# One-pass variance with a pivot, and modulation tiles one by one with a lead of two chunks, in a hybrid attention layer

## The chip, the cores and the metric

The kernel runs on the 8 cores of one Trainium2 chip. Each core computes 128 of the 1024 rows of the output and gets all of x, turned so that its own rows stand last, and all of the weights. The metric is the device time in microseconds of the slowest core. Engines are called by name: TensorE (PE in the profile), VectorE (DVE), ScalarE (ACT), GpSimd (POOL); SP is the queue that issues most transfers.

## The reference

One decoder layer, cut to what the change touches: the modulation vectors come from a product of c with a large matrix, x is normalised over its 2048 channels, and the modulated h is multiplied with the input weights.

```
ada = c @ w_ada[l] + b_ada[l]                 # (1, 3 x 2048)
shift, scale, gate = jnp.split(ada, 3, axis=-1)
mu  = mean(x); var = mean(square(x - mu))      # over the channels
h   = (x - mu) * rsqrt(var + 1e-5) * (1 + scale) + shift
proj = h @ w_in[l]                             # q, k, v, forget logits, gates ...
```

Behind it stand the forgetting attention (8 heads), the sliding-window attention, gates, branch and output products, and a last layer norm. None of these is changed.

## The kernel before, in words

Every fp32 product is made of three passes on high and low parts (`hi*hi`, `hi*lo`, `lo*hi`): ScalarE rounds a tile to its high part, VectorE subtracts to get the low part, TensorE multiplies. The channels lie on the partitions, in KD = 16 rows of 128 channels; the 1024 tokens lie along the free dimension.

The opening has these stages.

- SP issues, in order, small inputs, x in 8 pairs of rows (1 MB each, L529), the first four modulation tiles (2 MB each, `load_ada`, L513) and three weight half chunks (`load_start`, L520: `w_start_a`, 384 KB, and `w_start_b`, 256 KB). The later loads follow a sorted list: a weight half chunk waits until VectorE has split the one that had its slot (3 slots), a modulation tile until TensorE has summed the one that had its slot (4 slots, `ADA_SLOT`).
- Mean: TensorE sums x over the channels with a matrix of ones as rows land (L1300). ScalarE copies the parts, TensorE spreads the mean over the partitions (L1305).
- Variance: VectorE subtracts the mean from each row (L920), ScalarE squares (L660), TensorE sums (L1311). The first four modulation tiles (`ADA_EARLY`) are summed between these and after them (L1269), and folded together (L1281). The inverse deviation is made of eight columns and spread (L1325).
- Chunks k = 0 to 15. VectorE: `scaled(k + 1)` (L944, x times deviation times scale into a buffer of two), `h_lo` of row k (L952), low part of `w_start_a` (L956) and of `w_start_b` (L959), and last the modulation add of tile k + 4 (L964). ScalarE: `h_hi` (L675), splits (L633, L641) and the copy of a tile's rows (L648) between the two splits. TensorE: 12 products for K and V (L1251), 3 for the first half of Q (L1242 to L1244), the sum of modulation tile k + `ADA_LEAD` = k + 5 (L1269, 32 matmuls), 3 for the second half of Q, 2 for the forget logits (L1336), the fold of tile k + 5 (L1290). The sum of a tile waits for the add of the tile before it, as both use one bank.
- After chunk 15 TensorE runs the forget logits' second half (L1336, 32 matmuls) and then a scheduled list of weight pieces (K and V units of the other heads, own-token products) with attention between them. GpSimd loads the gate bias and the key mask (L588, L590) once all 32 half chunks have been used.

`fold` reduces the four 32-row groups of a sum to one column for each half of the tile: 4 short matmuls. `own(...)` makes an engine wait for its own instruction.

Of the kernel before, what the change touches and what calls it, by code (L numbers as in the profile page):

```python
# [8 lines left out]
ALU = mybir.AluOpType  # L9
# [47 lines left out]
ADA_EARLY = 4  # L57
ADA_LEAD = 5

ADA_SLOT = [k % 4 if k < 12 else (0, 1, 3, 0)[k - 12] for k in range(KD)]  # L60
# [195 lines left out]
def build(nc):  # L256
# [22 lines left out]
    with ctx:  # L279
# [23 lines left out]
        var8 = sb("var8", [P, 8])  # L303
        std8 = sb("std8", [P, 8])
# [76 lines left out]
        with ExitStack() as s:  # L381
# [33 lines left out]
        early_rows = [work[:, 0, HALF:], work[:, 1, HALF:]]  # L415
# [9 lines left out]
        names = """ones_ready ident_ready mask_ready pick_ready sel_ready mean_summed part_copied mean_ready centered squared sq_summed  # L425
            var_summed var_ready std_ready r_small r_spread r_ready t_ready h_hi_ready h_lo_ready ada_summed early_copied early_folded
            early_mod row_copied row_folded row_mod flw_ready
# [40 lines left out]

        def mod_wait(eng, k):

            if k < ADA_EARLY:
                eng.wait_ge(S["early_mod"], 1)
            else:
                eng.wait_ge(S["row_mod"], k - ADA_EARLY + 1)

# [30 lines left out]
        with nc.Block() as block:  # L506
            @block.sync
            def _(sp):
# [28 lines left out]
                free += [(ADA_BEFORE[k] - ADA_LEAD + 0.6, load_ada, k) for k in range(4, KD)]  # L537
# [3 lines left out]
                sp.wait_ge(S["row_folded"], KD - ADA_EARLY)  # L541
# [25 lines left out]
            def _(pool):  # L567
# [14 lines left out]
                for g in range(4):  # L582
# [5 lines left out]
                pool.dma_start(spare[0:FOX_HEADS, :], b_gate.rearrange("o (j n) -> (o j) n", j=FOX_HEADS)  # L588
                               ).then_inc(L["gate_bias"], 16)
                pool.dma_start(fg_e[:], key_valid.broadcast_to([FOX_HEADS, SEQ])).then_inc(L["valid"], 16)  # L590

# [19 lines left out]
            def _(act):  # L611
# [31 lines left out]
                def row_copy(k):  # L643

                    act.wait_ge(S["ada_summed"], k + 1)
                    if k >= ADA_EARLY + 2:
                        act.wait_ge(S["row_folded"], k - ADA_EARLY - 1)
                    nc.scalar.copy(ada_row[k % 2], T[:, 0:2 * P]).then_inc(S["row_copied"], 1)  # L648
# [4 lines left out]
                act.wait_ge(S["mean_summed"], 1)  # L653
                nc.scalar.copy(mean_part, U[:, 0, :]).then_inc(S["part_copied"], 1)
                for k in range(KD):
                    act.wait_ge(S["centered"], k + 1)
# [4 lines left out]
                act.wait_ge(S["ada_summed"], 2)  # L661
                nc.scalar.copy(early_rows[0], T[:]).then_inc(S["early_copied"], 1)
                act.wait_ge(S["var_ready"], 1)
                nc.scalar.activation(std8[:], var8[:], ACT.Sqrt).then_inc(S["std_ready"], 1)
                act.wait_ge(S["ada_summed"], 4)
                nc.scalar.copy(early_rows[1], W0[:]).then_inc(S["early_copied"], 1)
                act.wait_ge(S["r_spread"], 1)
                nc.scalar.copy(stat_b[:, 0:HALF], U[:, 0, :]).then_inc(S["r_ready"], 1)
                for k in range(KD):
                    if k == 8:  # L670
                        act.wait_ge(S["ada_summed"], 11)
                    if k == 12:
                        act.wait_ge(S["ada_summed"], 15)
# [4 lines left out]
                    if k + ADA_EARLY < KD:  # L678
                        row_copy(k + ADA_EARLY)
# [180 lines left out]

                for p in range(AHEAD):
                    split_hi(p)
# [22 lines left out]
            def _(dve):  # L885
# [39 lines left out]
                ts(var8[:], SB[:, 1, 0:8], LN_EPS, None, ALU.add).then_inc(S["var_ready"], 1)  # L925
# [8 lines left out]
                dve.wait_ge(S["early_folded"], 1)  # L934
# [298 lines left out]
            def _(pe):  # L1233
# [24 lines left out]
                def ada(k):  # L1258
# [4 lines left out]
                    elif k > ADA_EARLY:  # L1263
                        pe.wait_ge(S["row_mod"], k - ADA_EARLY)
# [357 lines left out]
```

## Time and profile before

| | us |
|---|---|
| median of 3 runs | 980.08 |
| lowest, highest | 977.42, 980.42 |
| the profiled execution | 975.42 |
| its span (slowest core, core 0) | 973.6 |
| spans of the 8 cores | 958.1 to 973.6 |

| engine | busy us | share of the span |
|---|---|---|
| PE, matmul | 857.1 | 88% |
| PE, weight load | 658.1 | 68% |
| DVE | 526.1 | 54% |
| ACT | 413.8 | 42% |
| POOL | 94.8 | 10% |

The chain of work that ended last has PE for 64% of the span, DMA for 13%, DVE for 7% and ACT for 5%. Shares of busy time are averages over stages; the opening is the first fifth of the span. Times in the views are microseconds from the span's start; PEclk is the granted TensorE clock as a share of 2.4 GHz.

### The profile page before, as it was taken

Reading aid. Unit: us, or ns where it says so; the run is one execution under the profiler, and the core shown is the slowest. Engines: PE = TensorE matmul, PEld = TensorE weight load, DVE = VectorE, ACT = ScalarE, POOL = GpSimd, SP = SyncE. Lnnn points to the kernel's source line nnn. Section 1 sums busy time; section 2 is a strip of 40 time slices with the busy share of each in tenths; the row PEclk is TensorE's granted clock in tenths of the full one; section 3 lists DMA queues with packets and bytes.
Section 4 is the critical chain, followed back from the end, with each engine's and each line's share of the span. In section 5 each row is a group of like instructions: output and inputs, shape, how many; then the busy total and the mean of one; then the engine's idle time right before and its main releaser. Section 6 shows DMA issues by size and latency. Waiting matters only on the chain.

```text
span 973.6 us, 13971 instructions; the slowest of 8 cores (958.1 to 973.6 us)
## 1 busy us (share of the span) xinstructions
PE 857.1 (88%) x4300; PEld 658.1 (68%) x4300; DVE 526.1 (54%) x744; ACT 413.8 (42%) x687; POOL 94.8 (10%) x86
## 2 busy tenths in 40 slices
PE   3795898998899999999999999999996788986792
PEld 0253566776687877888887877888874676764562
DVE  0352444738545545534554644334435774787895
ACT  0251333533544333323333524444346565654771
POOL 1000000000000000000000000000012231443460
PEclk9998799999899999999999999999999887999997
DMA  8999987432345665645565664344459664799971
GB/s 229 337 323 330 297 274 255 121 121 97 113 139 160 207 198 177 205 144 167 169 209 181 194 196 151 109 141 130 134 157 322 240 207 137 215 325 306 319 276 44
DMA packets 57672, 196.09 MB, mean 201 GB/s; under 512 B 6256, under 2 KB 6904, under 8 KB 55296
## 3 DMA queue, kind: packets, MB, share of 16 engines
q1 hardware_dynamic: 50656, 181.52, 58.6%
q10 hardware_dynamic: 6880, 13.63, 4.2%
q8 instruction: 37, 0.61, 0.3%
q14 instruction: 35, 0.29, 0.1%
q0 software_dynamic: 64, 0.04, 0.0%
HBM read 188.88 MB, written 6.29 MB: 200 GB/s over the span
## 4 chain that ended last, share of the span: by engine, by line
PE 64%; DMA 13%; DVE 7%; ACT 5%; issue 5%; SPq 3%; ACTq 1%; DVEq 0%; POOL 0%; POOLq 0%
PE units L1251 33%; DMA w_raw<-w_start_b 6%; PE own_bank L1242 5%; PE own_bank L1244 5%; PE own_bank L1243 5%; DMA late_f<-w_main 5%; DMA x_raw<-x_turned 2%; PE turn_bank L1269 2%; DVE w_lo L898 2%; SPq L560 2%; PE units L1311 1%; ACT w_hi L625 1%; PE units L1242 1%; PE units L1244 1%; PE units L1243 1%
## 5 line engine op out<-in xcount | busy, mean ns | idle before, releaser
L898 DVE TENSOR_TENSOR w_lo<-w_raw,w_hi 128x512 fp32r<-128x512 f32 x247 | 169.6, 708 | 229.9 <-ACT w_hi L625 229.2
L625 ACT CAST w_hi<-w_raw 128x512 fp32r<-128x512 f32 x259 | 154.7, 621 | 235.2 <-PE units L1251 170.1
L1251 PE MATMUL units<-h_hi,w_hi 128*128 128x512 f32 x512 | 163.2, 400 | 1.1 <-DVE w_lo L956 0.7
L1251 PE MATMUL units<-h_lo,w_hi 128*128 128x512 f32 x512 | 160.8, 396 | 0.0
L1251 PE MATMUL units<-h_hi,w_lo 128*128 128x512 f32 x512 | 160.6, 395 | 0.0
L1251 PEld LDWEIGHTS units<-h_hi,w_lo 128*128 128x128 f32 x512 | 97.1, 190 | 22.0
L1251 PEld LDWEIGHTS units<-h_lo,w_hi 128*128 128x128 f32 x512 | 96.9, 189 | 21.9
L1251 PEld LDWEIGHTS units<-h_hi,w_hi 128*128 128x128 f32 x512 | 93.7, 190 | 21.4 <-issue 2.9
L1242 PE MATMUL own_bank<-w_hi,h_hi 128*128 128x512 f32 (+1 forms) x237 | 94.7, 399 | 10.3 <-DVE w_lo L898 7.1
L1243 PE MATMUL own_bank<-w_lo,h_hi 128*128 128x512 f32 (+1 forms) x237 | 91.0, 384 | 0.0
L1244 PE MATMUL own_bank<-w_hi,h_lo 128*128 128x512 f32 (+1 forms) x237 | 91.0, 384 | 0.0
L898 DVE TENSOR_TENSOR late_r<-late_f,late_r 128x512 fp32r<-128x512 f32 x58 | 53.3, 947 | 20.6 <-ACT late_r L625 19.7
L1242 PEld LDWEIGHTS own_bank<-w_hi,h_hi 128*128 128x128 f32 x237 | 45.5, 192 | 22.6 <-issue 14.3
L625 ACT CAST late_r<-late_f 128x512 fp32r<-128x512 f32 x72 | 42.0, 620 | 29.4 <-PE own_bank L1244 10.9
L1243 PEld LDWEIGHTS own_bank<-w_lo,h_hi 128*128 128x128 f32 x237 | 45.4, 192 | 9.3 <-issue 1.0
L1244 PEld LDWEIGHTS own_bank<-w_hi,h_lo 128*128 128x128 f32 x237 | 45.2, 191 | 9.5
L594 POOL MEMSET late_r<- 128x1024 f32 x1 | 1.0, 964 | 518.9 <-PE units L1251 518.9
L1079 DVE SCALAR_TENSOR_TENSOR gate_acc<-w_raw,c_sb,gate_acc 128x512 f32<-128x512 f32 x60 | 44.9, 748 | 6.8 <-DMA w_raw<-w_main 3.6
L607 POOL TENSOR_TENSOR w_lo<-late_f,w_hi 128x512 fp32r<-128x512 f32 x29 | 41.5, 1431 | 62.0 <-ACT w_hi L625 62.0
L959 DVE TENSOR_TENSOR w_lo<-w_raw,w_hi 128x512 fp32r<-128x512 f32 x16 | 11.1, 692 | 61.7 <-ACT w_hi L641 61.7
L898 DVE TENSOR_TENSOR w_lo<-late_f,w_hi 128x512 fp32r<-128x512 f32 x31 | 34.9, 1154 | 10.6 <-ACT w_hi L625 10.4
L625 ACT CAST w_hi<-late_f 128x512 fp32r<-128x512 f32 x60 | 35.1, 618 | 9.1 <-DMA late_f<-w_main 5.0
(301 smaller groups left out, 1294.4 us busy)
## 6 DMA issues: line engine op xcount, KB each, us to landing
w_raw<-w_main SPq DMA_DIRECT2D x178, 512.0 KB, 4.4
late_f<-w_main SPq DMA_DIRECT2D x66, 512.0 KB, 13.7
ada_ring<-w_ada_tiles SPq DMA_DIRECT2D x9, 2048.0 KB, 20.8
ada_more<-w_ada_tiles SPq DMA_DIRECT2D x7, 2048.0 KB, 21.6
x_raw<-x_turned SPq DMA_DIRECT2D x8, 1024.0 KB, 16.8
w_raw<-w_start_a SPq DMA_DIRECT2D x16, 384.0 KB, 7.3
staged<-staging ACTq DMA_DIRECT2D x20, 256.0 KB, 2.7
late_f<-staged ACTq DMA_DIRECT2D x18, 256.0 KB, 14.2
```

Source lines behind the costliest of these rows:

```text
L560: sp.dma_start(raw_buffers[slot], w_main[k].rearrange("p (b n) -> p b n", b=2)).then_inc(raw_loaded[slot], 16)
L607: nc.gpsimd.tensor_tensor(slot_lo[w_slot(w)], raw, slot_hi[w_slot(w)].bitcast(F32), ALU.subtract).then_inc(S["pool_lo"], 1)
L625: nc.scalar.copy(slot_hi[w_slot(w)], raw).then_inc(S["piece_hi"], 1)
L898: tt(slot_lo[w_slot(w)], raw, slot_hi[w_slot(w)].bitcast(F32), ALU.subtract).then_inc(S["piece_lo"], 1)
L959: tt(open_lo_b, raw, open_hi_b.bitcast(F32), ALU.subtract).then_inc(S["start_b_lo"], 1)
L1079: ins = stt(out=gate_acc[:], in0=raw, scalar=c_sb[:, r:r + 1], in1=gate_acc[:], op0=ALU.mult, op1=ALU.add)
L1242: mm(dst, s_hi, m_hi_, start=start, stop=False, skip_group_check=True)
L1243: mm(dst, s_hi, m_lo_, start=False, stop=False, skip_group_check=True)
L1244: return mm(dst, s_lo, m_hi_, start=False, stop=stop, skip_group_check=True)
L1251: last = mm(U[:, banks + a, :], w, h[:, k, halves[a]], start=(k == 0 and part == 0), stop=(stop and part == 2))
L1269: last = mm(bank[g:g + 32, cols], c_sb[:, r:r + 1].broadcast_to([P, 32]), ada_tile(k)[:, r, :], start=(r < 4), stop=(r >= KD - 4), skip_gr ...
L1311: last = mm(U[g:g + 32, 1, :], ones[:, 0:32], squares[:, k % (KD // 2), a * HALF:(a + 1) * HALF], start=(k < 2), stop=(k >= KD - 2), skip_ ...
```

## The change

The mean of channel row 0 of x (128 channels) is taken as a pivot for every token, as soon as the first pair of x has landed. Each row has the pivot subtracted as it lands, and TensorE sums both the differences and their squares. The variance is the mean square less the square of the mean of the differences. The residual mean is spread to `mean_b` and subtracted in `scaled(k)`, ahead of the scaling, waiting for its own result. The four early tiles are no longer a group: every tile is summed in the bank T, copied, folded and added by itself. Tiles 0 and 1 are done ahead of the chunks, and tile k + 2 in chunk k (`ADA_LEAD = 2`), where its add stands at the end of VectorE's iteration k. The order of the slots and SP's list follow. The two loads of GpSimd (gate bias, key mask) are issued by ScalarE, and the scratch for GpSimd's transfers is set to 1024.

```diff
-ADA_EARLY = 4
-ADA_LEAD = 5
-ADA_SLOT = [k % 4 if k < 12 else (0, 1, 3, 0)[k - 12] for k in range(KD)]
+ADA_LEAD = 2
+ADA_SLOT = [k % 4 if k < 8 else (0, 1, 3, 0, 1, 0, 1, 0)[k - 8] for k in range(KD)]
...
-                free += [(ADA_BEFORE[k] - ADA_LEAD + 0.6, load_ada, k) for k in range(4, KD)]
+                free += [(ADA_BEFORE[k] - ADA_LEAD + 0.3, load_ada, k) for k in range(4, KD)]
...
-                act.wait_ge(S["mean_summed"], 1)
-                nc.scalar.copy(mean_part, U[:, 0, :]).then_inc(S["part_copied"], 1)
+                act.wait_ge(S["pivot_summed"], 1)
+                nc.scalar.activation(stat_b[:], U[:, 2:4, :].rearrange("p a t -> p (a t)"), ACT.Copy, scale=1.0 / P
+                                     ).then_inc(S["pivot_ready"], 1)
...
                     open_split_a(k)
-                    if k + ADA_EARLY < KD:
-                        row_copy(k + ADA_EARLY)
+                    if k + 1 < KD:
+                        row_copy(k + 1)
                     open_split_b(k)
...
+                act.wait_ge(S["open_used"], START_CHUNKS)
+                act.dma_start(spare[0:FOX_HEADS, :], b_gate.rearrange("o (j n) -> (o j) n", j=FOX_HEADS)
+                              ).then_inc(L["gate_bias"], 16)
+                act.dma_start(fg_e[:], key_valid.broadcast_to([FOX_HEADS, SEQ])).then_inc(L["valid"], 16)
...
-                dve.wait_ge(S["mean_ready"], 1)
-                mean_b = U[:, 2:4, :].rearrange("p a t -> p (a t)")
+                dve.wait_ge(S["pivot_ready"], 1)
                 for k in range(KD):
-                    tt(x_raw[:, k, :], x_raw[:, k, :], mean_b, ALU.subtract).then_inc(S["centered"], 1)
+                    dve.wait_ge(x_loaded[k // 2], 16)
+                    tt(x_raw[:, k, :], x_raw[:, k, :], stat_b[:], ALU.subtract).then_inc(S["pivoted"], 1)
...
+                def modulation(q):
+                    dve.wait_ge(S["row_folded"], q + 1)
+                    c = 2 * P + 2 * (q % 2)
+                    tt(mod[:, :, q:q + 1], T[:, c:c + 2].unsqueeze(2), b_ss[:, :, q:q + 1], ALU.add
+                       ).then_inc(S["row_mod"], 1)
...
                 def scaled(k):
-                    mod_wait(dve, k)
+                    own(tt(x_raw[:, k, :], x_raw[:, k, :], mean_b[:], ALU.subtract))
+                    dve.wait_ge(S["row_mod"], k + 1)
...
                 scaled(0)
+                modulation(1)
                 for k in range(KD):
                     if k + 1 < KD:
                         scaled(k + 1)
...
                     tt(open_lo_b, raw, open_hi_b.bitcast(F32), ALU.subtract).then_inc(S["start_b_lo"], 1)
-                    q = k + ADA_EARLY
-                    if q < KD:
-                        dve.wait_ge(S["row_folded"], q - ADA_EARLY + 1)
...
+                    if k + 2 < KD:
+                        modulation(k + 2)
...
                 for k in range(KD):
+                    pe.wait_ge(S["pivoted"], k + 1)
+                    last = part_sum(0, x_raw[:, k, :], k)
+                    if k == KD - 1:
+                        last.then_inc(S["parts_summed"], 1)
+                    if k:
+                        sq_sum(k - 1)
+                sq_sum(KD - 1)
...
+                ada(0)
+                pe.wait_ge(S["mean_small"], 1)
+                pe.wait_ge(S["ident_ready"], 1)
+                spread(mean8, 2).then_inc(S["mean_spread"], 1)
                 pe.wait_ge(S["r_small"], 1)
+                last = spread(r8, 0)
                 last.then_inc(S["r_spread"], 1)
-                early_fold()
-                ada(ADA_EARLY)
-                row_fold(ADA_EARLY)
+                row_fold(0)
+                ada(1)
+                row_fold(1)
```

TensorE's chunk loop keeps its form in both: `ada(k + ADA_LEAD)` after the first half of Q, `row_fold(k + ADA_LEAD)` after the forget logits.

## Rows read from the trace of the kernel before

**Rows 1.** The page's header: span and instructions.

```profile
span 973.6 us, 13971 instructions; the slowest of 8 cores (958.1 to 973.6 us)
```

**Rows 2.** By stretches: us, busy PE, PEld, DVE, ACT, POOL, clock, DMA share, GB/s.

```profile
76.50:88.90 12.40, 12.39 (x71) 8.76 (x71) 3.78 (x5) 1.26 (x3) 0.00 (x0) 0.86 1.01 341
88.90:99.10 10.20, 0.01 (x3) 0.04 (x4) 0.92 (x3) 1.64 (x3) 0.00 (x0) 0.61 0.98 326
99.10:142.00 42.90, 39.47 (x278) 26.71 (x279) 19.17 (x23) 12.90 (x21) 0.00 (x0) 0.89 0.95 300
```

**Rows 3.** The chain in order of time: start us, us, what.

```profile
10.72 23.28 DMA x_raw<-x_turned
...
60.09 1.07 PE units L1311 x4
...
71.57 1.29 DVE work L944
...
76.42 20.90 DMA w_raw<-w_start_b
```

**Rows 4.** TensorE by the timeline: start us, us, line, form, count.

```profile
105.28 0.71 PE L1251 MATMUL units<-h_hi,w_hi 128*128 128x512 f32 x2
...
108.91 1.93 PE L1269 MATMUL turn_bank<-ada_more,c_sb 128*32 128x256 f32 x32
...
112.03 0.50 PE L1290 MATMUL turn_bank<-fold,w_raw 128*128 128x1 f32 x4
112.39 0.48 PE L1251 MATMUL units<-h_hi,w_hi 128*128 128x512 f32 x1
...
196.81 0.63 PE L1251 MATMUL units<-h_hi,w_hi 128*128 128x512 f32 x2
...
201.47 0.39 PE L1336 MATMUL turn_bank<-h_hi,flw_r 128*40 128x512 f32 x1
```

**Rows 5.** VectorE and ScalarE by the timeline, chunk 2's preparation.

```profile
98.78 0.15 DVE L964 TENSOR_TENSOR mod<-turn_bank,b_ss 128x2 f32<-128x2 f32 x1
98.86 1.27 DVE L944 SCALAR_TENSOR_TENSOR work<-x_raw,mod,stat_b 128x1024 f32<-128x1024 f32 x1
100.05 1.28 DVE L952 SCALAR_TENSOR_TENSOR h_lo<-work,mod,h_hi 128x1024 fp32r<-128x1024 f32 x1
101.25 0.95 DVE L956 TENSOR_TENSOR w_lo<-w_raw,w_hi 128x768 fp32r<-128x768 f32 x1
...
99.03 0.81 ACT L633 CAST w_hi<-w_raw 128x768 fp32r<-128x768 f32 x1
102.89 0.37 ACT L648 COPY w_raw<-turn_bank 128x256 f32<-128x256 f32 x1 [3.04 <-PE turn_bank L1269]
```

**Rows 6.** One line's instructions: count, ns min/median/max, first and last start.

```profile
L920 DVE TENSOR_TENSOR x_raw<-x_raw,units x16: 1207/1210/1222, 40.6 to 57.5; 128x1024 f32<-128x1024 f32 x16
...
L1300 PE MATMUL units<-x_raw,ones x64: 1030/1061/1062, 11.4 to 35.1; 128*32 128x512 f32 x64
...
L1311 PE MATMUL units<-squares,ones x64: 589/592/1062, 43.1 to 60.6; 128*32 128x512 f32 x64
```

**Rows 7.** First weight load's issue; landing of `w_raw` loads, then of `ada_ring` tiles.

```profile
22.49 2.52 SPq L520 DMA_DIRECT2D w_raw<-w_start_a  x1
...
DMA to landing us min/median/max: 2.6/6.8/38.5
...
DMA to landing us min/median/max: 9.8/20.8/29.5
```

**Rows 8.** By stretches (columns of rows 2), TensorE's waits later in the kernel.

```profile
776.00:780.80 4.80, 0.09 (x1) 0.01 (x1) 4.49 (x7) 4.75 (x13) 1.89 (x1) 0.99 0.56 212
780.80:784.10 3.30, 3.27 (x8) 2.62 (x9) 0.75 (x1) 3.29 (x11) 0.20 (x1) 0.50 0.32 72
784.10:788.00 3.90, 3.90 (x25) 3.28 (x24) 2.47 (x4) 3.90 (x9) 1.36 (x1) 1.00 0.65 151
...
803.00:807.00 4.00, 0.00 (x0) 0.00 (x0) 2.44 (x4) 3.97 (x11) 0.84 (x1) 1.00 0.61 155
...
808.00:812.00 4.00, 4.00 (x19) 3.77 (x17) 0.20 (x1) 1.24 (x2) 1.28 (x1) 0.50 0.61 212
```

More of the change, by code:

```diff
@@ L303, in build @@
         var8 = sb("var8", [P, 8])
+        mean8 = sb("mean8", [P, 8])
+        mean_b = sb("mean_b", [P, SEQ])
         std8 = sb("std8", [P, 8])
@@ L669, in _ @@
                 for k in range(KD):
[L670 to L673, printed above, removed]
+                    if k in (8, 12):
+                        act.wait_ge(S["ada_summed"], max(q for q in range(KD) if ADA_SLOT[q] == k // 4) + 1)
                     act.wait_ge(S["t_ready"], k + 1)
@@ L924, in _ @@
                 dve.wait_ge(S["var_summed"], 1)
-                ts(var8[:], SB[:, 1, 0:8], LN_EPS, None, ALU.add).then_inc(S["var_ready"], 1)
+                nc.vector.tensor_copy(mean8[:], SB[:, 1, 0:8]).then_inc(S["mean_small"], 1)
+                dve.wait_ge(S["mean_small"], 1)
+                own(tt(w8[:], mean8[:], mean8[:], ALU.mult))
+                dve.wait_ge(S["var_summed"], 2)
+                stt(out=var8[:], in0=SB[:, 0, 0:8], scalar=LN_EPS, in1=w8[:], op0=ALU.add, op1=ALU.subtract
+                    ).then_inc(S["var_ready"], 1)
                 dve.wait_ge(S["var_ready"], 1)
@@ L1316, in _ @@
-                pe.wait_ge(S["part_copied"], 2)
-                for b in range(8):
-                    last = mm(SB[:, 1, b:b + 1], work[:, 1, (b % 4) * P:(b % 4 + 1) * P], spare[:, (b // 4) * P:(b // 4) * P + 1],
-                              start=True, stop=True)
-                last.then_inc(S["var_summed"], 1)
-                ada(3)
+                        last = mm(U[g:g + 32, bank, :], ones[:, 0:32], src[:, a * HALF:(a + 1) * HALF],
+                                  start=(k < 2), stop=(k >= KD - 2), skip_group_check=True)
@@ new lines, in _, with spread @@
+                sq_sum(KD - 1)
+                pe.wait_ge(S["part_copied"], 2)
+                for n in range(2):
+                    for b in range(8):
+                        last = mm(SB[:, 1 - n, b:b + 1], work[:, n, (b % 4) * P:(b % 4 + 1) * P],
+                                  spare[:, (b // 4) * P:(b // 4) * P + 1], start=True, stop=True)
+                    last.then_inc(S["var_summed"], 1)
+                def spread(src, bank):
+                    for b in range(8):
+                        last = mm(U[:, bank + b // 4, (b % 4) * P:(b % 4 + 1) * P], src[:, b:b + 1].broadcast_to([P, P]),
+                                  ident[:], start=True, stop=True)
+                    return last
@@ L1322, in _ @@
+                ada(0)
+                pe.wait_ge(S["mean_small"], 1)
+                pe.wait_ge(S["ident_ready"], 1)
+                spread(mean8, 2).then_inc(S["mean_spread"], 1)
                 pe.wait_ge(S["r_small"], 1)
-                pe.wait_ge(S["ident_ready"], 1)
-                for b in range(8):
-                    last = mm(U[:, b // 4, (b % 4) * P:(b % 4 + 1) * P], r8[:, b:b + 1].broadcast_to([P, P]), ident[:],
-                              start=True, stop=True)
+                last = spread(r8, 0)
```

93 lines of the change are left out of this document (28 added, 65 removed).

## The prediction

> **What bounds the kernel now.** I first read the page's header: the program is one long span [rows 1], so what matters is where the change lies in it. All of it lies in the opening (statistics of x, modulation vectors, and the sixteen chunks that make the first K, V and Q projections), apart from two small loads. I call the start of chunk 0's first matmul T0 and the start of the second forget pass, after chunk 15, the end of the opening. They are at 76.5 us and at 201.47 us [rows 2, 4]. From the second on, the order of work is the same in both kernels and nothing waits for a fixed hour, so a shift of the opening's end is a shift of the whole.
>
> Next I read the opening by stretches [rows 2]. The reader should see two things. From 76.5 to 142 us the DMA engines are at 0.95 to 1.01 of their time: modulation tiles of 2 MB and weight chunks come at 300 to 341 GB/s. And from 88.9 to 99.1 us TensorE stands still. The chain says why [rows 3]: the half chunk issued at 76.42 us took 20.90 us to land, since modulation tiles had been queued ahead of it. So the first part of the opening is bound by transfers, and the later part by TensorE's own work.
>
> Then I read one chunk in steady state on TensorE [rows 4]: units from 105.28, the modulation tile's sum from 108.91, its fold from 112.03, and the next chunk's units from 112.39, without a gap. A chunk with a tile costs 7.11 us. The last chunk, without a tile, runs from 196.81 to 201.47: 4.66 us.
>
> **The statistics.** Before, the mean is finished only when all of x is in (34.0 us), then come subtraction, squares and sums, and the first scaled row starts at 71.57 us [rows 3]. After, chunk 0 of x gives a pivot, and subtraction (1.21 us each [rows 6]) and squares keep up with the landing: two subtractions are 2.4 us, and a pair of x lands in 23.28 / 8 = 2.9 us [rows 3]. The last one ends near 34.0 + 2 x 1.2 = 36.5 us. TensorE now makes two sums per row. Four column groups run together, two instructions each: 2 x 0.592 = 1.2 us a row at the fast level and 2 x 1.061 = 2.1 us at the slow one [rows 6]. So the sums end between 40 us and, if TensorE stays slow from 17.5 us on, 17.5 + 16 x 2.1 = 51 us. From the last squares to the first scaled row it took 71.57 - 60.09 = 11.5 us [rows 3]; the new second spread (mean) and the small mean steps add about 3. The statistics are thus ready at 55 us, at worst 66.
>
> That is not what chunk 0 waits for. w_start_a's first chunk is issued at 22.49, behind x and four tiles, and the longest landing of the group, 38.5 us, is its own: it lands at 61.0 us [rows 7]. Behind it in the new order stand, one after the other: ScalarE's split 0.81 and the copy of tile 1's rows 0.37 [rows 5] (the new code copies tile 1 only after that split), the fold 0.50 [rows 4], the modulation add 0.15, then on VectorE the new subtraction of the residual mean 1.21 (by the nearest row, the same shape [rows 6]) plus 0.1 of handing over, the scaling 1.19, h_lo 1.20, and the low part of w 0.95 + 0.08, start to start [rows 5]. 61.0 + 0.81 + 0.37 + 0.1 + 0.50 + 0.1 + 0.1 + 1.3 + 1.19 + 1.20 + 1.03 = 67.7. T0 moves from 76.5 to 67.7: 8.8 us won. With the slow sums (66 us) it would win about 4.
>
> **The lead.** This is the step that decides. In both kernels TensorE sums tile k + lead in chunk k and folds it as the chunk's last work. VectorE, at the end of its iteration k, waits for a fold. Before, the lead is 5 and the add at the end of iteration k is of tile k + 4, which was folded in chunk k - 1: long done. After, the lead is 2 and the add at the end of iteration k is of tile k + 2, which is folded at the end of chunk k. Behind this wait, in VectorE's program, stand the subtraction and scaling of row k + 2, then h_lo of row k + 1 and the low part of chunk k + 1's weights. TensorE can't start chunk k + 1 without the last two. So TensorE's chunk and VectorE's iteration, which ran side by side, now run one after the other, for k = 0 to 13.
>
> Its price per chunk, from the end of the fold: the fold ends at 112.03 + 0.50 = 112.53, 0.14 after the point where the next chunk used to start [rows 4]; 0.1 to hand over; 0.08 to the next start after the add; 1.21 + 0.1 for the subtraction, which the own chain waits out; 1.19 scaling; 1.20 h_lo; 0.95 + 0.08 w_lo [rows 5, 6]. Sum 5.05, say 5.1 us. Of this 1.3 is the new subtraction, the rest was there and hidden. A small lead alone would not cost this; waiting for a fold of the same chunk does.
>
> **The clock.** A TensorE that stands for 5 us out of 12 doesn't keep its clock. In this trace it sits idle from 776.1 to 780.8 us; the clock granted in the next 3.3 us is 0.50, that is 1.2 GHz, and then it returns to 1.00. After another wait of about 4 us the clock is 0.50 for all of 808 to 812 us [rows 8]. After the 10.2 us wait the stretch from 99.1 us has 0.89 over 42.9 us [rows 2]: 0.11 x 42.9 x 2 = 9.4 us at the slow level, more than one restart. Bounds for one restart: 0 (it stays fast), and 7.1 (the whole chunk at half rate). I take 4 us at the slow level, near the 3.3 and the 4.0 of the rows, in which half the work is done: 2.0 lost. There are 15 restarts (chunks 0 to 14).
>
> The Trainium skill, TensorE: Matmul & The Clock Gate, section HAM oscillation — how this bites in real kernels, describes just such a loop: bursts parted by waits go back to the slow clock in every iteration. It speaks against this change. The rows above agree for waits of over 4 us; by the page each of the 15 restarts would be slow at first, which is what the sum takes.
>
> **Transfers in the loop.** SP issues a tile only when the last tile of its slot is summed, and the next two half chunks behind it: about 5.5 us into a chunk. The quickest tile took 9.8 us to land [rows 7]; the half chunks behind add 0.8 and 1.2 at 330 GB/s. They land 16.1 and 17.3 after the chunk's start, which is 3.9 and 5.1 into the next chunk of a 12.2 us period. They are needed about 5 us in. So transfers cost nothing, or up to 2 us a chunk if they land as late as the median 20.8, of which most is queueing before. I take nothing and keep 2 for the range.
>
> **Two small loads** leave POOL's queue for ScalarE's, ahead of three weight splits. Both wait for the same signal as before. They cost ScalarE's queue perhaps 1 us, and TensorE has 32 forget matmuls of 0.23 to do then (from 201.47 [rows 4]): 7.4 us of cover. Without that cover they would cost that 1 us. Nothing.
>
> **The sum.** End of the opening after: 67.7 + 14 x (7.1 + 5.1) + 15 x 2.0 + 2 x 4.66 = 67.7 + 170.8 + 30.0 + 9.3 = 277.8 us. Before: 201.5. Difference +76.3. The profiled execution took 975.4 (span 973.6 [rows 1]), so 1051.7; the median of the runs is 980.1, 4.7 above it, so **1056**.
>
> **The rivals.** *The clock holds.* If five idle microseconds don't lower it, the 30.0 falls away: 1026. Against: rows 8. Chance 0.12. *The clock never returns.* Fold, tile sum and short bursts keep TensorE at 1.2 GHz: chunks of 14.2 in place of 9.1, that is 15 x 5.1 more, 1056 + 76 = 1132. For: in the x phase the matmuls lasted 1.061 us though TensorE worked 2.1 us of the 2.9 of each pair [rows 3, 6]. Against: dense units of 3.4 us stand first in every chunk. Chance 0.06. *The transfers become the wait.* A half chunk comes 2 us late in each of 14 chunks: 1056 + 28 = 1084. Chance 0.10. *Faster: the wait is hidden and the earlier start stays.* The place is VectorE's wait for tile k + 2; it decides from the point at which the fold is done 5 us ahead of the chunk's end. Then the chunks stay at 7.1 and the 8.8 us of T0 are kept: 980.1 - 8.8 = 971. For: transfers were full and the earlier T0 uses them no worse. Against: the fold is written as the chunk's last work, and a tile's sum ends only 1.2 us before it [rows 4]. Chance 0.04. *No change:* gain and waits cancel, which asks for 0.6 us per chunk in place of 5.1. Also the case that the statistics don't get shorter (slow sums) belongs here as a part: it takes 4 us off the gain, no more. Chance 0.02.
>
> **How the numbers follow.** My forecast, 1056 with its small changes in the restart's price (1.3 to 3.3 us each: 1045 to 1076), has 0.66. The range takes in the clock that holds (1026, with some room for a price of 4.7 in place of 5.1) and late transfers (1084): 1021 to 1085, which leaves out 0.12. About 0.3% is what a measurement of this kernel can tell from no change. Faster 0.04, within it 0.02, slower 0.94.
>
> **What the profile of the changed kernel would show.** T0 near 68 us. In the waits, TensorE's units (or own weights) waiting for VectorE's w_lo about 14 times, 5 us each; VectorE's modulation add waiting for the fold each time. A period of 14 us between tile sums. A granted clock near 0.5 for some 4 us in each period, and DMA's share in the opening falling from 0.95 to about 0.6. The second forget pass starting near 278 us, and all that follows as before. It would be wrong if the modulation add found its fold done, if w_start landed late, or if T0 were beyond 72.

## The result, and the profile after

The change makes the kernel slower: 1079.86 us (median of four runs, 1070.59 to 1082.19) against 979.59 for the kernel before, a ratio of 1.101 (95% interval 1.094 to 1.108). I had predicted 1056 with a range of 1021 to 1085. The same kernel run again later, as one of the experiments, took 1061.49 us (1057.81 to 1063.47), a ratio of 1.085 (1.081 to 1.088). So the time lies within the range in both cases, above the forecast by 24 us in the first and by 5.5 in the second. The two runs are called "after" and "after, again" below, because their difference has to be explained too. In single executions of either kernel the cores of one die get a lower clock than those of the other and the time is longer (1046.01 us in one of the kernel before); the ratios leave such executions out.

First the page's header and its lines of clock and DMA share, which stand against [rows 1].

```profile
span 1079.9 us, 14113 instructions; the slowest of 8 cores (1056.4 to 1079.9 us)
...
PEclk9877666667787888999999999999999887799997
DMA  7985635254223345556454646634435956399981
```

A slice of these lines is 27 us. The clock is down from slice 3 to slice 16, far beyond the place where the opening ends, and the DMA share in the opening falls to 2 to 6 tenths, from the 0.95 to 1.01 of [rows 2].

Next the chain, from the landing of the first weight chunk to the third chunk of the opening (start us, us, what). It answers to [rows 3] and [rows 4].

```profile
21.23 38.69 DMA w_raw<-w_start_a
...
67.31 5.17 PE units L1253 x12
...
81.95 4.72 PE units L1253 x12
...
90.59 0.41 PE turn_bank L1276 x4
...
91.10 0.16 DVE mod L935
91.26 1.14 DVE x_raw L944
...
92.87 1.04 issue
93.91 1.28 DVE h_lo L958
95.19 0.88 DVE w_lo L962
...
96.20 1.19 PE units L1253 x2
```

Here the whole mechanism can be read in one piece. The fold (L1276) is the last matmul work of the chunk and ends at 91.00. Only then comes VectorE's modulation add (L935), the new subtraction (L944), the scaling (behind the 1.04 of "issue"), h_lo (L958), w_lo (L962), and only then the next chunk's units: 96.20 - 91.00 = 5.2 us in which TensorE does nothing.

How often that happens, from the waits between 60 and 320 us (engine and line, waited for what: total us, times, the longest).

```profile
ACT w_hi L629 <- DMA w_raw<-w_start_b: 108.3, 10, 11.4
DVE mod L935 <- PE turn_bank L1276: 87.4, 15, 10.2
...
PE units L1253 <- DVE w_lo L962: 77.9, 15, 5.2
```

VectorE waits for the fold 15 times, and TensorE waits for VectorE 15 times, 77.9 / 15 = 5.2 us each. ScalarE also waits long for half chunks of w_start_b. Whether that wait costs something is a question for the experiments.

Last the stretches (columns as in [rows 2]): chunks 0 to 13, the last two chunks, and the 140 us behind them.

```profile
67.30:277.50 210.20, 137.33 (x785) 94.79 (x785) 74.33 (x85) 39.10 (x56) 0.00 (x0) 0.69 0.46 152
277.50:290.40 12.90, 12.90 (x40) 10.00 (x41) 3.21 (x4) 0.62 (x1) 0.18 (x1) 0.66 0.46 144
290.40:430.00 139.60, 136.38 (x550) 110.75 (x549) 74.25 (x115) 57.01 (x89) 0.77 (x1) 0.80 0.38 121
```

The period is 210.2 / 14 = 15.0 us, of which TensorE is busy 137.33 / 14 = 9.8 and waits 5.2. The opening ends at 290.4, against 201.5 before: +88.9 us. What follows takes 1079.9 - 290.4 = 789.5 us, against 973.6 - 201.5 = 772.1: +17.4. Together that is the +106.3 between the two spans. For 140 us after the opening TensorE is busy 98% of the time and yet has a clock of 0.80, where it had 0.98 before. That second part was in no step of the prediction. The row of the kernel before that this is set against (core 0, same columns):

```profile
201.50:341.10 139.60, 131.81 (x597) 104.62 (x596) 77.99 (x122) 59.46 (x94) 1.89 (x3) 0.98 0.43 136
```

### The profile page after: what moved, and what is told of

Its sections match the earlier page's. It is cut to its first block, busy times and chain, and to the rows that moved or that the text cites. A ratio compares the mean times of both kernels' runs of the same rounds, so it can differ in the third digit from the quotient of the medians.

```text
span 1079.9 us, 14113 instructions; the slowest of 8 cores (1056.4 to 1079.9 us)
## 1 busy us (share of the span) xinstructions
PE 911.2 (84%) x4332; PEld 704.1 (65%) x4332; DVE 546.9 (51%) x765; ACT 416.7 (39%) x691; POOL 93.1 (9%) x84
## 4 chain that ended last, share of the span: by engine, by line
PE 69%; DVE 11%; DMA 8%; issue 5%; ACT 3%; SPq 2%; ACTq 1%; DVEq 0%; POOL 0%; POOLq 0%
PE units L1253 37%; PE own_bank L1244 6%; PE own_bank L1245 5%; PE own_bank L1246 5%; DMA w_raw<-w_start_a 4%; PE turn_bank L1267 3%; DMA late_f<-w_main 2%; DVE h_lo L958 2%; DMA w_raw<-w_main 2%; DVE x_raw L944 2%; DVE w_lo L890 1%; PE units L1244 1%; DVE w_lo L962 1%; DVE late_r L890 1%; PE units L1246 1%
## 5 line engine op out<-in xcount | busy, mean ns | idle before, releaser
L613 ACT CAST w_hi<-w_raw 128x512 fp32r<-128x512 f32 x259 | 154.9, 621 | 251.2 <-PE units L1253 185.3
L1253 PE MATMUL units<-h_hi,w_hi 128*128 128x512 f32 x512 | 181.1, 438 | 78.5 <-DVE w_lo L962 77.9
L1253 PE MATMUL units<-h_lo,w_hi 128*128 128x512 f32 x512 | 175.2, 426 | 0.0
L1253 PE MATMUL units<-h_hi,w_lo 128*128 128x512 f32 x512 | 174.4, 424 | 0.0
L1253 PEld LDWEIGHTS units<-h_hi,w_hi 128*128 128x128 f32 x512 | 103.9, 211 | 101.9 <-issue 80.8
L1253 PEld LDWEIGHTS units<-h_lo,w_hi 128*128 128x128 f32 x512 | 107.3, 210 | 26.1
L1253 PEld LDWEIGHTS units<-h_hi,w_lo 128*128 128x128 f32 x512 | 106.5, 208 | 25.7
L1244 PE MATMUL own_bank<-w_hi,h_hi 128*128 128x512 f32 (+1 forms) x237 | 97.4, 411 | 6.1 <-DVE w_lo L890 2.9
L1245 PE MATMUL own_bank<-w_lo,h_hi 128*128 128x512 f32 (+1 forms) x237 | 93.4, 394 | 0.0
L629 ACT CAST w_hi<-w_raw 128x512 fp32r<-128x512 f32 x16 | 9.9, 619 | 117.9 <-DMA w_raw<-w_start_b 108.3
L935 DVE TENSOR_TENSOR mod<-turn_bank,b_ss 128x2 f32<-128x2 f32 x16 | 2.6, 161 | 87.4 <-PE turn_bank L1276 87.4
```

What stands on the lines that cost most here:

```text
L613: nc.scalar.copy(slot_hi[w_slot(w)], raw).then_inc(S["piece_hi"], 1)
L1244: mm(dst, s_hi, m_hi_, start=start, stop=False, skip_group_check=True)
L1245: mm(dst, s_hi, m_lo_, start=False, stop=False, skip_group_check=True)
L1253: last = mm(U[:, banks + a, :], w, h[:, k, halves[a]], start=(k == 0 and part == 0), stop=(stop and part == 2))
```

## Is the tail part of the change? The same kernel again

No edit. 

> The changed kernel as it is, on the chip of the next three, to set their scale: in its own profile the granted clock was 0.81 between restarts and for 140 us behind the opening, in those of the first experiments it was 1.00 there. If that level is the kernel's own, the run takes 1070 to 1082 us with 0.81 again. If it comes and goes between executions, chunks take 9.5 us and waits 5.3, the opening ends near 286 us in place of 290, what follows takes 772 in place of 789, and the run takes 1058 to 1066 us.

Measured: 1061.49 us, ratio 1.085 (1.081 to 1.088). The same stretches, of the slowest core:

```profile
68.90:269.40 200.50, 127.63 (x785) 89.08 (x785) 74.35 (x85) 39.05 (x56) 0.00 (x0) 0.79 0.53 160
...
280.10:420.00 139.90, 132.46 (x602) 104.37 (x601) 79.34 (x123) 60.16 (x94) 0.74 (x1) 0.99 0.45 136
```

The wait is the same, (200.50 - 127.63) / 14 = 5.2 us, but TensorE is busy only 127.63 / 14 = 9.1 us a chunk, and behind the opening the clock is 0.99. The period is 14.3, the opening ends at 280.1. So the low clock behind the opening doesn't belong to the change alone: it was there in one execution and not in another of the same program. The times say the same of the others: the four executions of after took 1070 us or more, the four of after, again 1064 or less. What the clock looks like inside one wait and restart shows that it moves between 0.50 and 1.00 here:

```profile
135.00:138.80 3.80, 0.00 (x0) 0.00 (x0) 3.49 (x4) 1.08 (x2) 0.00 (x0) 1.00 0.00 0
139.80:143.00 3.20, 3.17 (x8) 2.52 (x9) 0.49 (x1) 0.00 (x0) 0.00 (x0) 0.50 0.03 5
...
148.00:149.90 1.90, 1.90 (x13) 1.31 (x9) 0.00 (x0) 0.37 (x1) 0.00 (x0) 1.00 0.31 69
```

TensorE waits at a clock of 1.00, restarts at 0.50, which is 1.2 GHz, and is back at 1.00 before the chunk ends. In the first execution of after it had 0.80 to 0.82 over a long time instead, which is neither of these levels. It was there within the opening too: the third to the twelfth of the modulation tiles' sums take 2.24 us each, and the others 1.86, as all of them do in after, again. On core 7 of that execution it ends earlier:

```profile
280.00:340.00 60.00, 57.41 (x220) 43.78 (x219) 32.67 (x51) 19.62 (x30) 0.96 (x1) 0.82 0.31 94
340.00:430.00 90.00, 85.59 (x403) 69.58 (x402) 46.22 (x72) 40.47 (x64) 0.00 (x0) 0.98 0.49 154
```

This core ends at 1066.1, 13.8 us ahead of the slowest. The Trainium skill, TensorE: Matmul & The Clock Gate, section Seeing it yourself, tells of a third level of the clock at 13/16, put on a whole die as a limit of peak current when three of its cores run dense matmuls. The 0.80 to 0.82 of these rows agrees with that level. The trace does not agree that it holds for a whole die: cores 6 and 7 had 1.00 from 350 us on, while cores 4 and 5 of the same die stayed at 0.81 until 430. That it is this limiter was not tested, and why one execution met it and the other didn't stays open.

There is a smaller part of the tail that does belong to the change. In after, again what follows the opening took 1061.9 - 280.1 = 781.8 us, at a clock of 0.99, against 772.1 before. The stretch from the opening's end to the last of the units matmuls varies little from core to core. Its median takes 519 to 520 us in the kernel before and in the two experiments that keep its statistics, and 523 to 524 in the ten profiles of kernels with the new statistics that follow the first. Nearly all of the difference is in the units matmuls themselves, at a clock of 1.00 and with the same number of them. The rows are those of the units line alone (us, busy PE, busy PEld, clock, DMA share, GB/s), core 1 of the kernel before and core 0 of the experiment with both edits together, below:

```profile
197.90:717.00 519.10, 320.85 (x1344) 251.35 (x1344) 1.00 0.51 158
...
204.00:727.50 523.50, 325.13 (x1344) 251.13 (x1344) 1.00 0.50 157
```

325.13 - 320.85 = 4.3 us. So some 4 us of the slowdown come after the opening in every kernel with the change. It is no matter of the chip: on one chip the stretch takes 519.6 us in the kernel before with one edit (before_act, below) and 523.2 in lead3_late. What makes these matmuls longer was not tried and stays open.

The experiments ran on three chips. Each ratio is against the kernel before on the same chip, where it took 974 to 979 us; so differences in us between experiments of different chips hold to some 5 us.

## The wait on a fold of the same chunk

**The kernel before, with its lead cut from five to four.** This has none of the new statistics. It makes the add at the end of VectorE's iteration k wait for a fold of chunk k. Each tile's sum comes one chunk later by it, and so do the tiles' transfers; four tiles are still ahead.

```diff
-ADA_LEAD = 5
+ADA_LEAD = 4
...
-                    if k + ADA_EARLY < KD:
-                        row_copy(k + ADA_EARLY)
+                    if k and k + ADA_EARLY - 1 < KD:
+                        row_copy(k + ADA_EARLY - 1)
...
-                ada(ADA_EARLY)
-                row_fold(ADA_EARLY)
```

> The kernel before with one number changed, a lead of 4 in place of 5 (tile 4 is then summed in chunk 0, and ScalarE copies tile k + 3 in its iteration k, so that it does not wait itself). The add at the end of VectorE's iteration k is then of a tile folded in the same chunk, though nobody needs it for four chunks. Theory: the wait alone costs. 12 chunks (0 to 11) pay 0.14 + 0.1 + 0.08 + 1.19 + 1.20 + 1.03 = 3.8 us of VectorE's work, without the mean's subtraction, and a restart of the clock, 2.0 to 2.8 us: 69 to 79 us, less the 15 us or so that TensorE waited for transfers before. The run takes 1030 to 1050 us. Rival (it is the small number of tiles ahead, or the statistics part, that costs): a lead of 4 has tiles enough ahead, and the run stays at 975 to 990 us.

Measured: 1036.24 us, ratio 1.055 (1.048 to 1.062). The chain of one chunk:

```profile
103.64 5.40 PE units L1251 x12
...
112.95 0.35 PE turn_bank L1290 x4
...
114.84 1.28 DVE h_lo L952
116.11 0.88 DVE w_lo L956
...
117.13 1.19 PE units L1251 x2
```

And its waits in the opening (total us, times, the longest):

```profile
PE units L1251 <- DVE w_lo L956: 51.5, 13, 5.3
```

The wait is 51.5 / 13 = 4.0 us, against 5.2 in after: the difference is the subtraction that this kernel doesn't have. One tile less of lead turns a kernel of 980 us into one of 1036. So the distance between the fold and the add costs time by itself, without the one-pass variance. That it is most of the cost in the change as well is shown below, where the wait is moved.

**The new subtraction.** 

```diff
-                    own(tt(x_raw[:, k, :], x_raw[:, k, :], mean_b[:], ALU.subtract))
```

> The changed kernel without the subtraction of the residual mean in the scaling, so that h keeps that mean: it leaves out this part of the normalisation. Theory (the subtraction stands in VectorE's unhidden stretch): TensorE's wait falls from 5.2 to 3.7 us in each of 14 chunks, 14 x 1.5 = 21 us, and the run takes about 1058 us; chunk 0 also starts 1.5 us earlier. Rival (another wait would end last in its place, a half chunk that lands 4 us into the chunk): less than 8 us.

A single execution took 1048.73 us. More of them give an interval:

> The changed kernel without the subtraction of the residual mean (left out, as in no_mean), timed in rounds, to be set against the ratio 1.0847 of the changed kernel. Theory (1.2 to 1.3 us of each 5.2 us wait, in 15 waits): 15 to 20 us less, a ratio of 1.065 to 1.070. Rival (the first look's 31 us was the kernel's): a ratio below 1.06.

Measured: 1050.86 us, ratio 1.078 (1.073 to 1.082), which is between after, again (1.085) and what I had expected, and fits neither theory. The wait went as forecast, as its waits show:

```profile
PE units L1252 <- DVE w_lo L961: 59.9, 15, 4.0
```

The clock did not, by the stretch of chunks 0 to 13 on the same core:

```profile
66.48:258.32 191.84, 135.77 (x785) 94.98 (x785) 58.47 (x71) 39.07 (x56) 0.00 (x0) 0.75 0.47 168
```

The wait fell by 1.2 us, from 5.2 to 4.0. But TensorE is now busy 135.77 / 14 = 9.7 us a chunk, in place of 9.1: 0.6 of the 1.2 is given back. The restart costs 9.7 - 7.1 = 2.6 us after a wait of 4.0, and 9.1 - 7.1 = 2.0 after one of 5.2. The kernel above has the same 4.0 wait, and its twelve units matmuls take 5.40 us; in fill, below, where the clock holds, they take 3.04. But the length of the wait is not what sets this. In after, again the wait is 5.2 us each time, and the same twelve matmuls take from 4.30 to 5.46 us (start us, us, what):

```profile
197.69 4.33 PE units L1253 x12
211.48 5.46 PE units L1253 x12
```

In no_mean_again they take 5.36 to 5.46 in each of the 15 chunks, so every restart there is as dear as the dearest in after, again. What decides when the clock comes back is not shown.

**The clock alone.** Five matmuls whose result nobody reads are put behind each fold, so that TensorE works through most of the wait.

```diff
                         row_fold(k + ADA_LEAD)
+                        for _ in range(FILLERS):
+                            mm(SB[64:128, 1, :], ones[:, 0:64], stat_b[:, 0:HALF], start=True, stop=True,
+                               skip_group_check=True)
```

> The changed kernel with five more matmuls on TensorE behind each fold (64 output rows of a bank's unused half, 512 columns, fp32; nobody reads them), 4.3 us at the full clock, within the 5.2 us wait. Theory (0.8 us of the miss per chunk, and 2.0 of the forecast, are the clock that falls in the wait): the granted clock at the start of the units stays at 0.8 to 1.0 in place of 0.50, the 12 unit products take 2.8 to 3.4 us in place of 5.2, the period falls from 15.0 to about 12.7 us, and the run takes 1040 to 1055 us. Rival (the clock is not set by these waits, or the denser work makes the lower clock after the opening last longer): 1070 us or more.

Measured: 1035.08 us, ratio 1.054 (1.045 to 1.062). The opening by stretches: most of it, one wait, and the units behind that wait.

```profile
68.00:225.00 157.00, 147.59 (x823) 80.22 (x827) 63.74 (x73) 30.90 (x46) 0.00 (x0) 0.98 0.56 197
...
102.70:107.95 5.25, 4.48 (x12) 1.29 (x11) 4.64 (x5) 0.00 (x0) 0.00 (x0) 1.00 0.87 275
107.95:111.00 3.05, 3.05 (x13) 2.50 (x14) 0.00 (x0) 0.00 (x0) 0.00 (x0) 1.00 0.91 366
```

The chain around the same wait:

```profile
102.41 0.35 PE turn_bank L1277 x4
...
107.95 3.04 PE units L1254 x12
...
120.44 3.03 PE units L1254 x12
```

The chunk's real work still stands for 5.2 us (fold's end 102.76 to units at 107.95), but the clock is 1.00 and the period 120.44 - 107.95 = 12.49 us: 7.3 of work and 5.2 of wait, with nothing left for a restart. Against after, again that is 14.3 - 12.5 = 1.8 us a chunk and 26 us in all (30 by the ratios, as the two ran on different chips). So the clock's share of the loss is worth about what I had put on it, 15 x 2.0 = 30 us, and it can be had back by matmuls whose result nobody reads. The wait itself remains.

## What the wait hides: the transfers

**The order of SP's queue.** Half chunks are issued ahead of the tile, not behind it.

```diff
-                free += [(ADA_BEFORE[k] - ADA_LEAD + 0.3, load_ada, k) for k in range(4, KD)]
+                free += [(ADA_BEFORE[k] - ADA_LEAD + 0.6, load_ada, k) for k in range(4, KD)]
```

> The changed kernel with only SP's list changed: a tile is issued behind the two half chunks of its chunk, not ahead of them (0.6 in place of 0.3 in the sort key). Theory (two loops lie over each other, VectorE's wait for the fold ends last and the transfers' loop is covered by it, with some 2 us to spare): no change against the changed kernel, within 8 us. Rival (the transfers' loop already sets the period): 15 us or more faster.

Measured: 1062.93 us, ratio 1.087 (1.084 to 1.090), no different from after, again. ScalarE's wait for w_start_b in the opening falls from 108.0 us in all to 0.5, and TensorE's for w_lo is 77.9 as it was. So that wait was hidden: while the wait for the fold stands, transfers cost nothing.

**The wait moved by one iteration, at the lead of two.** The add of tile k + 1 stands at the end of iteration k, and its fold was made in chunk k - 1.

```diff
-                modulation(1)
...
-                    if k + 1 < KD:
-                        scaled(k + 1)
...
-                    if k + 2 < KD:
-                        modulation(k + 2)
+                    if k + 1 < KD:
+                        modulation(k + 1)
+                        scaled(k + 1)
```

> The changed kernel with the lead of two kept, but VectorE's wait moved: at the end of iteration k it adds tile k + 1 (folded in chunk k - 1) and then scales row k + 1, in place of scaling row k + 1 first and adding tile k + 2 (folded in chunk k) last. Theory (VectorE's wait for the fold of the same chunk costs the time): the 15 waits of TensorE's units for w_lo, 5.2 us each and 77.9 in all, fall to under 1 us each, TensorE keeps its clock between chunks, the second forget pass starts near 200 us in place of 290, and the run takes 965 to 985 us. Rival (the lead of two itself costs it, by tiles and half chunks that land too late): the waits only change their name from w_lo to transfers, and the run stays above 1040 us.

Measured: 1040.75 us, ratio 1.061 (1.054 to 1.068). I had expected a time close to before's, and the rival took it. The wait for w_lo was nearly gone, 7.4 us in all. In its place the chain shows another loop (start us, us, what):

```profile
104.87 0.33 SPq L505
...
105.29 11.20 DMA w_raw<-w_start_b
118.25 3.67 PE turn_bank L1265 x32
...
121.98 0.33 SPq L505
```

The same in its waits:

```profile
ACT w_hi L629 <- DMA w_raw<-w_start_b: 89.3, 10, 11.3
```

A tile's sum in TensorE frees its slot. SP then issues the next tile of 2 MB and, right behind it, the half chunk, which takes 11.20 us to land because the tile is ahead of it. ScalarE splits it, VectorE makes the low part, and only then TensorE comes to its next sum. That loop closes after 121.98 - 104.87 = 17.1 us.

**Both edits together.**

> VectorE's wait moved as in move_wait, and SP's list changed as in order. Theory (with the wait moved, the half chunk that SP issues behind the 2 MB tile, 11.2 us to landing, became the bound, in a loop of sum, tile, half chunk, low part, add, next sum): the ACT wait for w_start_b falls from 89 us to under 45, chunks take 8.3 to 9.5 us, set by 2.75 MB at 330 GB/s, the opening ends at 190 to 210 us in place of 260, and the run takes 960 to 985 us. Rival (with a lead of two, tiles come too late whatever the order): the wait moves to the tile's own transfer and the run stays above 1020 us.

Measured: 986.22 us, ratio 1.008 (1.005 to 1.010), 1 us outside what I had expected. The same wait:

```profile
ACT w_hi L629 <- DMA w_raw<-w_start_b: 24.6, 10, 4.4
```

The half chunk's wait falls from 89.3 to 24.6 us and the opening ends at 201 to 207 us, near before's 201.5. Here the order of the queue is worth 55 us (1040.75 against 986.22), and with the wait for the fold in place it was worth nothing. The two waits lay one over the other. The kernel order differs from this one only in where VectorE waits, and it took 1062.93 on the same chip: 77 us for the wait on a fold of the same chunk, its restarts of the clock included.

## Is there something to win in the new statistics?

**A lead of three, with the half chunks first.** This keeps VectorE's program as the change has it, and makes the fold of tile k + 2 in chunk k - 1.

```diff
-ADA_LEAD = 2
+ADA_LEAD = 3
...
-                free += [(ADA_BEFORE[k] - ADA_LEAD + 0.3, load_ada, k) for k in range(4, KD)]
+                free += [(ADA_BEFORE[k] - ADA_LEAD + 0.6, load_ada, k) for k in range(4, KD)]
...
+                row_copy(1)
...
-                    if k + 1 < KD:
-                        row_copy(k + 1)
+                    if k + 2 < KD:
+                        row_copy(k + 2)
...
+                ada(2)
+                row_fold(2)
```

> The changed kernel with a lead of three: tiles 0 to 2 ahead of the chunks, tile k + 3 in chunk k, ScalarE's copy of tile k + 2 in its iteration k; VectorE's program is untouched and its add at the end of iteration k now finds tile k + 2 folded in chunk k - 1. SP's list puts half chunks ahead of tiles. Theory (a fold of the same chunk is what costs, and the one-pass statistics are worth 9 to 13 us of an earlier first chunk): no unhidden VectorE stretch, the first chunk at 63 us, the opening ends at 185 to 205 us, the run takes 955 to 980 us, at or below the kernel before. Rival (the opening is bound by transfers, which the earlier start doesn't speed up, and shorter leads make it worse): 985 to 1010 us.

Measured: 979.13 us, ratio 1.002 (0.9996 to 1.0036), at the upper edge of what I had expected: no faster than the kernel before, although chunk 0 starts at 62 to 64 us in place of 76.5. The stretches show where the 13 us went:

```profile
64.00:80.00 16.00, 13.15 (x71) 9.26 (x69) 4.47 (x4) 1.21 (x3) 0.00 (x0) 0.82 1.00 325
80.00:96.00 16.00, 10.52 (x80) 6.69 (x84) 7.89 (x10) 5.17 (x7) 0.00 (x0) 0.68 1.01 309
```

In the chain the largest piece of this time is a half chunk's landing, and in the waits it is ScalarE's for the same loads:

```profile
72.37 19.82 DMA w_raw<-w_start_b
```

```profile
ACT w_hi L629 <- DMA w_raw<-w_start_b: 49.2, 10, 11.5
```

The DMA engines are at 1.00 from 64 to 96 us. TensorE comes to the first chunks earlier and waits there for a half chunk issued at 72.37 that takes 19.82 us, as it did before with 20.90 [rows 3].

**The same kernel, started late on purpose.** Fourteen of the matmuls whose result nobody reads, as in fill, stand ahead of chunk 0.

```diff
+                for _ in range(LATER_BY):
+                    mm(SB[64:128, 1, :], ones[:, 0:64], stat_b[:, 0:HALF], start=True, stop=True,
+                       skip_group_check=True)
```

> lead3_order with 14 idle matmuls (12 us at the full clock) on TensorE ahead of chunk 0, so that chunks start at 75.5 us as in the kernel before, in place of 63.5. Theory (the transfers, 52 MB at 330 GB/s, set the opening's end; the half chunk behind the tiles stops chunk 1 until 92 us whenever chunk 0 starts, and the one-pass statistics' earlier start is lost in that wait): the opening ends at most 4 us later than in lead3_order and the run takes 977 to 984 us. Rival (the earlier start is worth its full size, and something else in the new kernel costs it again): 12 us later, 989 to 993 us.

Measured: 977.89 us, ratio 1.003 (1.000 to 1.005). Chunk 0 starts at 74.5 to 77.4 us, 12 us later, and the opening ends at 194 to 199 us, as it did without the delay (195.5 to 200). The chain:

```profile
61.21 14.87 PE score_banks L1334 x28
76.08 2.99 PE units L1255 x12
...
89.34 12.93 DMA w_raw<-w_start_b
```

The half chunk lands at 89.34 + 12.93 = 102.3 and is split at 102.40. It is the fourth of its kind, and without the delay ScalarE split the fourth at 101.83. So the delay has vanished in the wait for transfers, and the statistics' earlier end has no value in this kernel. That the total is the kernel before's and not a little less has one more reason, the 4 us of longer units matmuls: the opening of lead3_order ends at 198.7 us (median of its cores), and before's at 200.2.

**Half chunks from ScalarE's queue,** in this kernel and in the kernel before:

```diff
-                free = [((k - RAW_SLOTS) // 2 + 0.5, load_start, k) for k in range(RAW_SLOTS, START_CHUNKS)]
+                free = []
...
+                def load_start(j):
+                    if RAW_SLOTS <= j < START_CHUNKS:
+                        open_taken_wait(act, j - RAW_SLOTS)
+                        dst, (signal, _) = open_chunk(j)
+                        act.dma_start(dst, (w_start_a, w_start_b)[j % 2][j // 2]).then_inc(signal, 16)
...
+                    load_start(2 * k + 2)
...
+                    load_start(2 * k + 3)
```

> lead3_order with the half chunks from the fourth on issued by ScalarE in place of SP, so that they don't stand in SP's queue behind the 2 MB tiles. Theory (order in the queue, not bytes, makes the waits of 20 and 9 to 12 us for w_start_b): they fall to 3 to 6 us, the opening ends at 183 to 195 us in place of 199, and the run takes 962 to 976 us, faster than both kernels. Rival (bytes bind: both queues share the same 16 engines, and what the half chunks gain the tiles lose): 975 to 983 us.

> The kernel before with the half chunks from the fourth on issued by ScalarE in place of SP. Theory: TensorE's 10.2 us wait ahead of chunk 1 goes, later ones shrink, and the run takes 965 to 975 us. Rival (bytes bind): 976 to 984 us.

Measured: 984.14 us, ratio 1.009 (1.006 to 1.013), and for the kernel before with that edit 978.16 us, ratio 1.003 (1.000 to 1.006). Neither gains; the first is slower even than its rival's 983. In it the waits were only spread, as its waits show:

```profile
ACT w_hi L629 <- DMA w_raw<-w_start_b: 30.1, 6, 8.2
...
ACT w_hi L621 <- DMA w_raw<-w_start_a: 22.7, 6, 6.9
```

30.1 + 22.7 = 52.8 us stand against 49.2 us for w_start_b alone with SP's queue. My theory had been that, with half chunks already first in SP's list, the queueing behind a tile still binds. It doesn't. That the bytes bind fits the DMA share of 1.00 from 64 to 96 us; no run with fewer bytes was made. The Trainium skill says in DMA: Bandwidth & Descriptors, section Issuing engines are not separate DMA queues, that transfers begun by different engines share the same 16 DMA engines; these two runs agree.

No kernel of the study is faster than the kernel before.

## Why the prediction was right, and where its sizes were off

**The step that decides held.** "TensorE's chunk and VectorE's iteration now run one after the other", at 5.1 us a chunk: measured 5.2 from the fold's end, where the like part of the forecast was 4.9, as its 5.1 had 0.14 of the fold in it. The profile counts it 15 times: ahead of chunks 1 to 14, as forecast, and ahead of chunk 0, where it is part of T0. In the chain the terms are 0.10 to hand over, 0.16 for the add, 1.44 to the scaling's start, 1.21 for the scaling, 1.28 for h_lo and 1.01 to the units, from 91.00 to 96.20. The rival "the wait is hidden" (971) fell, and so did "no change". The kernel before with its lead cut shows the same wait without any other part of the change.

**T0.** Forecast 67.7, measured 67.3 and 68.9. The landing of w_start_a (21.23 + 38.69 = 59.9) was what it waited for, not the statistics. But my rival "faster" took it for granted that these 8.8 us would stay won once the wait was hidden. That was wrong: 12 us of later start cost nothing in lead3_late, where the opening ended as early. A rival with the wait removed should have had 980, not 971.

**The clock.** Forecast 2.0 us for a restart; after, again gives 14.3 - 7.1 - 5.2 = 2.0, and fill takes 1.8 of it away. The rows after waits of some 4 us elsewhere in the kernel [rows 8] were the right ones to read. The Trainium skill's account of such a loop (TensorE: Matmul & The Clock Gate, HAM oscillation — how this bites in real kernels) agrees: the clock fell in every period. The rival "the clock holds" (1026) fell with it; fill is that rival made true, and it took 1035.

**The term that was mis-sized** is the chunk's own work, "7.1 + 2.0": 9.8 us in the first execution, in which the clock stood near 0.81 for long stretches, and 9.1 in the other. Against the forecast's 9.1 that is 0.7 x 14 = 9.9 of the 12.6 us by which the opening ended later (290.4 against 277.8); the wait, 5.2 for 5.1, is 1.5 more; the last two chunks, with a clock of 0.66, are 1.6 more, and T0 takes 0.4 off. In after, again the opening ended at 280.1, 2.3 us late.

**The step that failed** is "all that follows as before". In the first execution what follows took 789.5 us in place of 772.1, at a clock of 0.80 for 140 us. In after, again it took 781.8 on its slowest core, at a clock of 0.99. I had two levels of the clock in mind, and had left the third out, although it lengthened only some executions. Some 4 us of it were in every kernel with the change, in units matmuls that take longer than before at the same clock, and for those I had no term. 12.6 and 17.4 us together are the 30 by which the profiled execution (1081.5 us) lies above my 1051.7 for it. The median misses by 24 and not 30, since the profiled execution of after lies 1.6 above its median, and that of before lay 4.7 below.

**Transfers in the loop** cost nothing, as forecast: order shows it. The DMA share of the opening fell further than I had said, to 0.46 and 0.53 and not 0.6. My reason was half right. Half chunks landed 11 us after their issue, and ScalarE waited 108 us for them in all, so they were far from free; the wait for the fold lay on top. The rival at 1084, transfers becoming the wait, has the right mechanism for a kernel in which the fold is no longer waited for, and move_wait is that kernel.

**The two small loads** show nowhere in the waits that end last. They were not tried by themselves, nor was the scratch for GpSimd's transfers, so that neither is ruled out as the cause of the 4 us.

## What to carry to other kernels

Where two in-order engines feed each other in a loop, count for each wait in which iteration the awaited thing is made: as long as it is the one before, the two run side by side; once it is the same one, their times add up. Here that was so even where the added tile was needed only four chunks later. Before such a wait is taken away, look at what else ends within it: here a loop of transfers of the same length lay below, and the fix was worth 21 us without the queue's order and 75 with it. And an earlier start is worth only what the next bound resource lets through: delay it on purpose, and see whether the end moves.

## What I had not expected of the hardware

- The granted clock was 0.80 to 0.82 until 140 us behind the opening on six of the eight cores in one execution, with TensorE busy 98% of that time. In another execution of the same program it was 0.99 there. The difference between the two medians is 18 us.
- The same 1344 units matmuls at a clock of 1.00 took 325.1 us of TensorE's time in a kernel with the change and 320.9 in the kernel before.
- A kernel with a shorter wait had dearer restarts: 2.6 us a chunk with waits of 4.0 us, 2.0 with waits of 5.2. After equal waits of 5.2 us the first twelve matmuls took from 4.30 to 5.46 us, against 3.04 at a clock of 1.00.
- Five matmuls behind each fold whose result nobody reads kept the clock at 1.00 through a 5.25 us wait of the real work and won 26 us (1035.1 against 1061.5).
